# A fused diffusion block: projection weights loaded in the front, inverted blocks stored pair by pair, 24 gathered rows added on the vector engine

## The chip, the cores and the metric

One core of a Trainium2 chip runs the whole kernel in one launch. The metric is the device time in microseconds, the median over runs of the same program. Engines are named as in the profile: PE (TensorE), DVE (VectorE), ACT (ScalarE), POOL (GpSimd), SP (SyncE, which here only issues transfers).

## The reference

One layer of a diffusion backbone over 512 latent tokens of width 1024, with 256 context tokens ahead of them, all in float32:

```
hx = rms_norm(x) * (1 + sc1) + sh1           # hc likewise from the context
z  = h @ w_in                                # projection of both
RWKV-7 in two directions over 16 heads of 64, the context first; pooling over a 64-wide grid
x  = x + gt1 * rms_norm(merge(...) @ w_o)
xb = rms_norm(x) * (1 + sc2) + sh2
q  = (xb @ w_q).reshape(n, 8, 2, 128)        # 8 heads, 2 halves
sv, si = top_k(einsum(q, sub_keys), 16)      # 128 keys a half
cs, ci = top_k(all 256 sums of pairs, 16)    # 16 experts of 16384, per head
gate = softmax(cs)
act  = gelu(einsum('nhed,nd->nhe', u_emb[idx], xb))
out  = x + gt2 * rms_norm(einsum('nhe,nhed->nd', gate * act, v_emb[idx]))
```

So each token reads 8 * 16 = 128 experts, each a row of u (1024 values) and a row of v (1024 values), which lie side by side in one row of 8 KB.

## The kernel before

The kernel is a sequence of stages: front, project, pools, invert, scan, mix, peer. In each stage every engine has its own list of instructions, written out by hand, and semaphores order them. A stage is a block; when its scope closes, the function `release` (L108) clears the stage's semaphores and puts a barrier over all engines (L110). Tiles are taken from and given back to the on-chip memory with the same scopes.

**Front** (L157). SP loads the small vectors, four pieces of the modulation weights of 2 MB (`wm`), the context (1 MB) and the tokens (2 MB). PE makes the modulation vector and transposes the tokens, ACT and DVE make the modulated inputs, each split in a high and a low part (`hx_hi`, `hx_lo`, `hc_hi`, `hc_lo`).

**Projection** (L303). The weights come in tiles of 1024 x 128 (512 KB), three buffers deep (`wraw`, L312). Tiles 0 to 2 are those of the low-rank inputs, then three for each of eight pairs of heads. For each, ACT copies the high part (`high`, L474, L480), DVE subtracts it for the low part (L593), and PE multiplies three times (L91 to L93). SP's list (L384 to L462) begins with `weights(0)`, `weights(1)`, `weights(2)` (L412), then the condition, the pair vectors, the low-rank weights, and so on in an order written by hand. The pairs' results go to `pair_record` in DRAM.

**Inversion** (L1023). In two halves of four pairs each, triangular 64 x 64 blocks are inverted. DVE inverts blocks of 32, PE and ACT turn them, and then PE makes the off-diagonal corners in six rounds of 16 blocks (`corner`, L1372), which ACT copies into `xb` (L1210 to L1214, each round counted twice in `s_zc`). A pair has 24 blocks. When all twelve copies of a half are done, SP stores its four pairs (`stored`, L1113 to L1116), 768 KB each, and the block ends when the second half's stores have landed. The scan's first load of each pair (L1463) opens the next stage.

**Peer** (L2206). Four tiles of 128 tokens. A tile is worked through in eight steps, one for each head, and a step in four quarters of four experts (`GR` = 4), numbered q = 0 to 3. For each quarter n:

- POOL gathers rows of `uv_in` (u and v, 8 KB for each of 128 tokens: 1 MB a row number) into a ring of slots (L2266 to L2275). In the first tile the ring has 12 slots (`RING`), afterwards 16 (`MORE`), since the memory of the query weights is in use until then. POOL waits until PE has used what was in the slot (`s_vd`).
- DVE takes four dot products with the tokens (`dots`, L2428, L2437), each over 128 x 1024 values.
- ACT applies gelu to the four (L2346), DVE multiplies by the gate values (`gc`, L2443): this is called the coefficient product below. ACT makes four 128 x 128 diagonals from it (`dg`, L2351).
- PE multiplies each diagonal by the v half of the row, in two matmuls of 512 columns that add up in the accumulator banks (L2542 to L2550):

```
pe.wait_ge(s_dg, i + 1)
for c in range(2):
    mm = pe.matmul(acc(t, c)[:, :], dg[:, n % 2, k, :], ring(i)[...])
mm.then_inc(s_vd, 1)
```

In f32 the profile shows two passes for a matmul, so four PE instructions for a row and sixteen for a quarter.

Beside the quarters of the first tile goes the query work of heads 3 to 7: DVE's low splits of the query weights (`low`, L2403, in quarters 1 and 3), a half of a query product on PE behind each quarter of steps 0 to 4 (L2554), and the scores of a head behind quarter 0 of steps 1 to 5 (`score`, L2519, L2529). ACT copies the scores (L2329 to L2335) and takes the exponential of the next step's gates (L2197) before the gelu of quarter 1. DVE finds the best experts of later steps: `best`, `pairs` and `numbers` behind the dots of quarters 1, 2 and 3, and `gates` behind `numbers` (L2474 to L2502). ACT loads a function table before each exponential and each gelu that follows one.

`res` (L2213) is a tile of 128 x 1024 that holds the tile's result (L2458 to L2461); nothing uses it before the first tile is done.

Of the kernel before, what the change touches and what calls it, by code (L numbers as in the profile page):

```python
# [19 lines left out]
P = 128  # L20
D = 1024
# [74 lines left out]
def build(nc, x, ctx_in, c_in, gvec_in, wmod, wrow_in, wlora_in, wpair_in, pvec_in, lora_in, wz_in, wpool_in,  # L96
# [16 lines left out]
    with top:  # L113
# [16 lines left out]
        with ExitStack() as mid:  # L130
            hx_hi = sb(mid, "hx_hi", [P, KT, SEQ], F32R)
            hx_lo = sb(mid, "hx_lo", [P, KT, SEQ], F32R)
            with ExitStack() as early:
                hc_hi = sb(early, "hc_hi", [P, KT, CTX], F32R)
                hc_lo = sb(early, "hc_lo", [P, KT, CTX], F32R)
                front(nc, sb, sem, locals())
                project(nc, sb, sem, locals())
            pools(nc, sb, sem, locals())
            invert(nc, sb, sem, locals())
# [17 lines left out]
def front(nc, sb, sem, g):  # L157
# [4 lines left out]
    with ExitStack() as st:  # L162
# [23 lines left out]
        with nc.Block() as block:  # L186
            @block.sync
            def _(sp):
                sp.dma_start(gv[:, :], g["gvec_in"]).then_inc(s_gv, 16)
                for b in range(NB):  # L190
                    sp.dma_start(wm[:, b, :, :], g["wmod"][b].rearrange("p (k n) -> p k n", k=KT)).then_inc(s_w[b], 16)
                    if b == 0:
                        sp.dma_start(xt[:, 0:2, :], g["ctx_in"].rearrange("o (t p) d -> p (o t) d", p=P)).then_inc(s_xc, 16)
                        sp.dma_start(xt[:, 2:6, :], g["x"].rearrange("o (t p) d -> p (o t) d", p=P)).then_inc(s_xx, 16)

# [107 lines left out]
def project(nc, sb, sem, g):  # L303
# [7 lines left out]
    with ExitStack() as st:  # L311
        wraw = sb(st, "wraw", [P, 3, KT, P])  # L312
# [38 lines left out]
        s_w = [sem(st, f"weights{k}_loaded") for k in range(3)]  # L351
# [31 lines left out]
        with nc.Block() as block:  # L383
            @block.sync  # L384
            def _(sp):
# [26 lines left out]
                weights(0)  # L412
                weights(1)
                weights(2)
# [608 lines left out]
def invert(nc, sb, sem, g):  # L1023
# [8 lines left out]
    with ExitStack() as st:  # L1032
# [34 lines left out]
        with nc.Block() as block:  # L1067
# [20 lines left out]
            def _(sp):  # L1088
# [24 lines left out]
                def stored(b):  # L1113
                    sp.wait_ge(s_zc, 12 * b + 12)
                    for i in range(NG):
                        sp.dma_start(x_dram[NG * b + i], xb[:, NE * 2 * i:NE * 2 * i + NE * 2, :].rearrange("p u t -> p (u t)")).then_inc(s_xs, 16)  # L1116
# [1089 lines left out]
def peer(nc, st, sb, sem, g):  # L2206
# [10 lines left out]
    NS = TT * HEADS  # L2217
    own = ExitStack()
# [23 lines left out]
         "peer_std", "peer_taken", "result_made", "out_stored"))  # L2242
    s_hc = (s_hc0, s_hc1)
# [17 lines left out]
    with nc.Block() as block:  # L2261
# [48 lines left out]
        def _(act):  # L2310
# [30 lines left out]
            def gelu(n):  # L2341
# [8 lines left out]
                for k in range(GR):  # L2350
# [45 lines left out]
        def _(dve):  # L2396
# [31 lines left out]
            def dots(s, q):  # L2428
# [12 lines left out]
                if n >= 2:  # L2441
                    dve.wait_ge(s_dg, GR * (n - 1))
                dve.tensor_tensor(gc[:, n % 2, :], ge[:, GR * q:GR * q + GR], rt.pe[:, s % ICR, GR * q:GR * q + GR],  # L2443
                                  ALU.mult).then_inc(s_gc, 1)

# [61 lines left out]
        def _(pe):  # L2507
# [30 lines left out]
            for s in range(NS):  # L2538
# [3 lines left out]
                for q in range(NQ):  # L2542
                    for k in range(GR):
                        n = NQ * s + q
                        i = GR * n + k
                        pe.wait_ge(s_dg, i + 1)
# [3 lines left out]
                        mm.then_inc(s_vd, 1)  # L2550
# [70 lines left out]
```

## Time and profile before

| | |
|---|---|
| median of 3 runs | 2604.24 us (2593.76 to 2605.2) |
| the profiled execution's own time | 2607.89 us |
| its span, first to last instruction | 2606.2 us |
| mean granted TensorE clock | 0.903 of full speed |
| busy in the span: PE, DVE, ACT, POOL | 2123.5, 1677.8, 863.1, 686.7 us |
| moved by DMA | 746.24 MB, of which 536.90 MB are gathered rows |

### The profile page before, as it was taken

What the parts mean: (1) busy time and instruction counts of PE and PEld (TensorE: products, weight loads), DVE (VectorE), ACT (ScalarE), POOL (GpSimd) and SP (SyncE); (2) the same over time, 40 slices, a digit from 0 to 9 for tenths busy, and PEclk for the clock granted to TensorE, in tenths of its full rate; (3) what the DMA queues carried; (4) which work ended last, traced back from release to release, by engine and by line L of the source; (5) the groups of instructions that cost most, each with busy time, mean ns of one, the idle gap of its engine ahead of it and who ended that gap; (6) DMA issues with size and microseconds to landing.
All of it is one profiled execution on the core that took longest, in us unless ns stands there. A gap on an engine that the chain in (4) does not pass through costs nothing.

```text
span 2606.2 us, 41261 instructions
## 1 busy us (share of the span) xinstructions
PE 2123.5 (81%) x16489; PEld 1334.7 (51%) x16489; DVE 1677.8 (64%) x3530; ACT 863.1 (33%) x1701; POOL 686.7 (26%) x576
## 2 busy tenths in 40 slices
PE   6899967788688999797899987777787777877776
PEld 2777745667578888676545533333333333323332
DVE  2589995289123444355776777777777777777764
ACT  4466652455523342323323222122131222222121
POOL 0000002000012121100434445444444444444441
PEclk9899988888678999798999989898988898899898
DMA  4467752623253343053899999999999999999995
GB/s 178 142 207 255 249 197 117 240 97 135 92 190 144 105 145 104 20 200 131 359 420 420 405 396 415 418 420 420 420 421 420 420 421 420 420 420 421 422 421 208
DMA packets 135887, 746.24 MB, mean 286 GB/s; under 512 B 17904, under 2 KB 25104, under 8 KB 69136
## 3 DMA queue, kind: packets, MB, share of 16 engines
q0 software_dynamic: 73728, 536.90, 49.7%
q1 hardware_dynamic: 60816, 204.61, 21.7%
q8 instruction: 130, 2.13, 0.3%
q10 hardware_dynamic: 1152, 2.10, 0.2%
q14 instruction: 61, 0.50, 0.1%
HBM read 685.76 MB, written 57.79 MB: 285 GB/s over the span
## 4 chain that ended last, share of the span: by engine, by line
DMA 30%; PE 12%; DVE 5%; issue 3%; ACT 2%; POOL 1%; DVEq 0%; ACTq 0%; POOLq 0%
DMA uvx<-in_uv_in,ic 28%; PE bank L2548 10%; DVE junk L2437 2%; DMA uv<-in_uv_in,ic 1%; POOL uvx L2274 1%; DMA scores_dram<-later 1%; PE bank L91 1%; PE bank L93 1%; PE bank L92 1%; ACT dg L2351 1%; PE bank L2529 1%; DVE wql L2403 0%; ACT ge L2346 0%; POOL uv L2274 0%; ACT L2346 0%
## 5 line engine op out<-in xcount | busy, mean ns | idle before, releaser
L2548 PE MATMUL bank<-uv,dg 128*128 128x512 f32 x1664 | 818.9, 650 | 205.2 <-ACT dg L2351 205.2
L2548 PEld LDWEIGHTS bank<-uv,dg 128*128 128x128 f32 x1664 | 336.7, 207 | 677.1 <-issue 404.8
L2274 POOL DMA_INDIRECT uv<-in_uv_in,ic x416 | 484.1, 1164 | 621.5 <-PE bank L2548 548.4
L2437 DVE SCALAR_TENSOR_TENSOR junk<-uv,gr 128x1024 f32<-128x1024 f32 x416 | 509.8, 1225 | 182.9 <-DMA uv<-in_uv_in,ic 153.5
L2346 ACT ACTIVATE ge<-dt_ 128x4 f32<-128x4 f32 x128 | 26.3, 206 | 946.9 <-DVE junk L2437 946.9
L2548 PE MATMUL bank<-uvx,dg 128*128 128x512 f32 x384 | 192.8, 660 | 51.0 <-ACT dg L2351 51.0
L2351 ACT ACTIVATE dg<-ident,gc_ 128x128 f32<-128x128 f32 x512 | 163.7, 390 | 29.4 <-DVE gc_ L2443 29.4
L2548 PEld LDWEIGHTS bank<-uvx,dg 128*128 128x128 f32 x384 | 78.6, 210 | 165.2 <-issue 94.3
L2437 DVE SCALAR_TENSOR_TENSOR junk<-uvx,gr 128x1024 f32<-128x1024 f32 x96 | 117.7, 1226 | 60.4 <-DMA uvx<-in_uv_in,ic 57.6
L2274 POOL DMA_INDIRECT uvx<-in_uv_in,ic x96 | 115.6, 1204 | 121.7 <-PE bank L2548 112.2
L91 PE MATMUL bank<-hx_hi,wzh 128*128 128x512 f32 x160 | 71.1, 444 | 30.4 <-DVE wzl L928 19.4
L869 POOL MEMSET uu<- 128x1920 f32 x4 | 6.8, 1698 | 324.8 <-POOLq L110 324.8
L91 PE MATMUL bank<-hc_hi,wh 128*128 128x256 f32 x216 | 67.8, 314 | 23.7 <-DVE wl L593 23.7
L91 PE MATMUL bank<-hx_hi,wh 128*128 128x512 f32 x216 | 84.4, 391 | 0.0
L92 PE MATMUL bank<-hx_lo,wh 128*128 128x512 f32 x216 | 84.4, 391 | 0.0
L93 PE MATMUL bank<-hx_hi,wl 128*128 128x512 f32 x216 | 84.0, 389 | 0.0
L1528 POOL TENSOR_TENSOR lv<-lk,ec 128x1536 f32<-128x1536 f32 x8 | 22.1, 2760 | 233.0 <-PE bank L1761 233.0
L2443 DVE TENSOR_TENSOR gc_<-ge,pe_ 128x4 f32<-128x4 f32 x128 | 20.8, 163 | 80.1 <-ACT ge L2346 80.1
L1289 DVE TENSOR_TENSOR gm<-gz,gt 96x124 f32<-96x124 f32 (+15 forms) x62 | 55.0, 888 | 21.7 <-ACT gt L1186 20.6
L92 PE MATMUL bank<-hx_lo,wzh 128*128 128x512 f32 x160 | 67.1, 420 | 0.0
L93 PE MATMUL bank<-hx_hi,wzl 128*128 128x512 f32 x160 | 66.7, 417 | 0.0
L1513 POOL MEMSET mge<- 128x64 f32 x1 | 0.2, 156 | 242.0 <-POOLq L110 242.0
(348 smaller groups left out, 4049.6 us busy)
## 6 DMA issues: line engine op xcount, KB each, us to landing
pair_record<-rec SPq DMA_DIRECT2D x40, 768.0 KB, 4.3
wt<-in_wrow_in SPq DMA_DIRECT2D x32, 512.0 KB, 4.4
wraw<-in_wpair_in SPq DMA_DIRECT2D x24, 512.0 KB, 3.6
xb<-pair_record SPq DMA_DIRECT2D x16, 768.0 KB, 6.1
wm<-in_wmod SPq DMA_DIRECT2D x4, 2048.0 KB, 20.9
wz<-in_wz_in SPq DMA_DIRECT2D x32, 256.0 KB, 3.2
wraw<-in_wq_in SPq DMA_DIRECT2D x16, 512.0 KB, 7.4
uv<-in_uv_in,ic POOLq DMA_INDIRECT x416, 28.2
```

The lines of the kernel that those rows point to most:

```text
L91: tensor.matmul(out, w_hi, x_hi, start=first, stop=False)
L92: tensor.matmul(out, w_hi, x_lo, start=False, stop=False)
L93: return tensor.matmul(out, w_lo, x_hi, start=False, stop=last)
L1289: ch(dve.tensor_tensor(o, gz[:, :, 0:n, u:u + 1].broadcast_to((NU, 4, n, w)), gt[b][:, :, u:u + 1, n:HB].broadcast_to((NU, 4, n, w)), ALU. ...
L1528: pool.tensor_tensor(lv[:, :, :, :], lk[:, :, :, :], wide, ALU.mult).then_inc(s_kp, 1)
L2274: pool.indirect_dma_start(ring(i), None, g["uv_in"], bass.IndirectOffsetOnAxis(ap=ic[:, s % ICR, k:k + 1], axis=0)).then_inc(su[row_slot[i ...
L2346: act.activation(ge[:, GR * q:GR * q + GR], dt[:, GR * q:GR * q + GR], ACT.Gelu).then_inc(s_ge, 1)
L2351: act.activation(dg[:, n % 2, k, :], ident[:, :], ACT.Copy, scale=gc[:, n % 2, k:k + 1]).then_inc(s_dg, 1)
L2437: dve.scalar_tensor_tensor(junk[:, :], ring(i)[:, 0:D], 1.0, hc[:, t % 2, :], ALU.mult, ALU.mult, accum_out=dt[:, k:k + 1]).then_inc(s_ud, 1)
L2443: dve.tensor_tensor(gc[:, n % 2, :], ge[:, GR * q:GR * q + GR], rt.pe[:, s % ICR, GR * q:GR * q + GR], ALU.mult).then_inc(s_gc, 1)
L2529: mm = pe.matmul(bank[4 + t // 2][:, o:o + NKEYS], qt_[:, b, t * P:t * P + P], kt[:, 2 * h + b, :], start=True, stop=True)
L2548: mm = pe.matmul(acc(t, c)[:, :], dg[:, n % 2, k, :], ring(i)[:, D + 512 * c:D + 512 * c + 512], start=h == 0 and q == 0 and k == 0, stop= ...
```

## The change

Three edits.

1. `wraw` and its three semaphores are made in the scope around front and projection, and the three low-rank weight tiles are loaded at the end of the front's list on SP, which then waits for them before the block ends. The projection's list no longer loads them. The new scope has a release of its own.
2. `stored(b)` of the inversion waits for each pair's own rounds (2, 3, 5 and 6 of 6) and not for all.
3. In the first tile, the fourth row of quarters 1, 2 and 3 of each of the eight steps (24 rows, `SHARED`) gets no diagonal and no matmul. DVE adds its v half, times its coefficient, to `res`, straight behind the coefficient product. After the last row PE adds `res` to the accumulator with the identity, two matmuls. The count `s_vd` of a shared row is given by the next row's matmul (it counts 2), so its slot is released with that row.

```diff
--- before.py
+++ after.py
@@ -131,6 +131,8 @@
             hx_hi = sb(mid, "hx_hi", [P, KT, SEQ], F32R)
             hx_lo = sb(mid, "hx_lo", [P, KT, SEQ], F32R)
             with ExitStack() as early:
+                wraw = sb(early, "wraw", [P, 3, KT, P])
+                s_w = [sem(early, f"weights{k}_loaded") for k in range(3)]
                 hc_hi = sb(early, "hc_hi", [P, KT, CTX], F32R)
                 hc_lo = sb(early, "hc_lo", [P, KT, CTX], F32R)
                 front(nc, sb, sem, locals())
@@ -192,6 +194,11 @@
                     if b == 0:
                         sp.dma_start(xt[:, 0:2, :], g["ctx_in"].rearrange("o (t p) d -> p (o t) d", p=P)).then_inc(s_xc, 16)
                         sp.dma_start(xt[:, 2:6, :], g["x"].rearrange("o (t p) d -> p (o t) d", p=P)).then_inc(s_xx, 16)
+                for q in range(3):
+                    sp.dma_start(g["wraw"][:, q, :, :], g["wlora_in"][:, q * KT * P:(q + 1) * KT * P].rearrange(
+                        "p (k n) -> p k n", k=KT)).then_inc(g["s_w"][q], 16)
+                for q in range(3):
+                    sp.wait_ge(g["s_w"][q], 16)
 
             @block.gpsimd
             def _(pool):
@@ -309,7 +316,6 @@
     HMU, OMU, HW, HKA, OKA, HRK, KK = 0, 3, 6, 10, 11, 12, 13
     SEG = ((0, CTX), (CTX, SEQ))
     with ExitStack() as st:
-        wraw = sb(st, "wraw", [P, 3, KT, P])
         wh = sb(st, "wh", [P, 2, KT, P], F32R)
         wl = sb(st, "wl", [P, 2, KT, P], F32R)
         lw = sb(st, "lw", [P, 2, 3, P])
@@ -348,7 +354,7 @@
         bo, ga = rec[:, RC_BO:RC_GA], rec[:, RC_GA:RC_N]
         FIELDS = {"r": (RC_R, RC_A), "a": (RC_A, RC_K), "k": (RC_K, RC_B), "b": (RC_B, RC_V), "v": (RC_V, RC_EC),
                   "o": (RC_EC, RC_GA), "g": (RC_GA, RC_N)}
-        s_w = [sem(st, f"weights{k}_loaded") for k in range(3)]
+        wraw, s_w = g["wraw"], g["s_w"]
         s_lw = [sem(st, f"lora_weights{k}_loaded") for k in range(2)]
         s_st = {f: sem(st, f"record_{f}_stored") for f in FIELDS}
         (s_pv, s_c, s_vec, s_hi, s_lo, s_z, s_zc, s_sh, s_zs, s_li, s_gi, s_l0, s_lt, s_af, s_ld, s_ex, s_sq, s_n2, s_mx, s_ln, s_rn,
@@ -409,9 +415,6 @@
                         sp.wait_ge(s_dot, m - MR + 1)
                     sp.dma_start(wt[:, m % MR, :], g["wrow_in"][m]).then_inc(s_wt[m % MR], 16)
 
-                weights(0)
-                weights(1)
-                weights(2)
                 sp.dma_start(cond[:, :], g["c_in"].broadcast_to((P, D))).then_inc(s_cb, 16)
                 sp.dma_start(pva[:, :, :], g["pvec_in"].rearrange("j p v -> p j v")).then_inc(s_pv, 16)
                 lora_weights(0)
@@ -1111,8 +1114,9 @@
                     sp.dma_start(gb_dram[j], yb[:, j % 2, :]).then_inc(s_bs[j % 2], 16)
 
                 def stored(b):
-                    sp.wait_ge(s_zc, 12 * b + 12)
                     for i in range(NG):
+                        last = (NE * 2 * (i + 1) - 1) // 16
+                        sp.wait_ge(s_zc, 12 * b + 2 * (last + 1))
                         sp.dma_start(x_dram[NG * b + i], xb[:, NE * 2 * i:NE * 2 * i + NE * 2, :].rearrange("p u t -> p (u t)")).then_inc(s_xs, 16)
 
                 pair(0)
@@ -2215,6 +2219,9 @@
     GR = 4
     NQ = TOPK // GR
     NS = TT * HEADS
+    SHARED = [i for i in range(SLOTS) if i % GR == GR - 1 and i // GR % NQ]
+    shared = lambda i: i in SHARED
+    diagonals = lambda i: i - sum(x < i for x in SHARED)
     own = ExitStack()
     rt = Router(own, sb)
     wh = sb(own, "wqh", [P, 2, KT, P], F32R)
@@ -2240,6 +2247,7 @@
          "iota_made", "best_found", "numbers_set", "gates_shifted", "gates_exp", "dve_chain_p", "u_used", "gelu_done",
          "coefficients", "diagonal_made", "v_used", "h2_loaded0", "h2_loaded1", "x2_loaded", "peer_squares", "peer_ms",
          "peer_std", "peer_taken", "result_made", "out_stored"))
+    s_add = sem(st, "shared_added")
     s_hc = (s_hc0, s_hc1)
     s_sl = [sem(st, f"scores_loaded{k}") for k in range(SCR)]
     acc = lambda t, n: bank[(0, 6)[t % 2] + n]
@@ -2347,7 +2355,7 @@
                 act.wait_ge(s_gc, n + 1)
                 if n >= 2:
                     act.wait_ge(s_vd, GR * (n - 1))
-                for k in range(GR):
+                for k in range(GR - shared(GR * n + GR - 1)):
                     act.activation(dg[:, n % 2, k, :], ident[:, :], ACT.Copy, scale=gc[:, n % 2, k:k + 1]).then_inc(s_dg, 1)
 
             def squares(t):
@@ -2439,9 +2447,18 @@
                 n = NQ * s + q
                 dve.wait_ge(s_ge, n + 1)
                 if n >= 2:
-                    dve.wait_ge(s_dg, GR * (n - 1))
+                    dve.wait_ge(s_dg, diagonals(GR * (n - 1)))
                 dve.tensor_tensor(gc[:, n % 2, :], ge[:, GR * q:GR * q + GR], rt.pe[:, s % ICR, GR * q:GR * q + GR],
                                   ALU.mult).then_inc(s_gc, 1)
+                i = GR * n + GR - 1
+                if shared(i):
+                    dve.wait_ge(s_gc, n + 1)
+                    c = gc[:, n % 2, GR - 1:GR]
+                    if SHARED.index(i):
+                        dve.wait_ge(s_add, SHARED.index(i))
+                        dve.scalar_tensor_tensor(res, ring(i)[:, D:2 * D], c, res, ALU.mult, ALU.add).then_inc(s_add, 1)
+                    else:
+                        dve.tensor_scalar(res, ring(i)[:, D:2 * D], c, None, ALU.mult).then_inc(s_add, 1)
 
             def mean(t):
                 dve.wait_ge(s_ssq, 2 * t + 2)
@@ -2543,11 +2560,18 @@
                     for k in range(GR):
                         n = NQ * s + q
                         i = GR * n + k
-                        pe.wait_ge(s_dg, i + 1)
+                        if shared(i):
+                            pe.wait_ge(s_add, SHARED.index(i) + 1)
+                            if i == SHARED[-1]:
+                                for c in range(2):
+                                    mm = pe.matmul(acc(t, c)[:, :], ident[:, :], res[:, 512 * c:512 * c + 512], start=False, stop=True)
+                                mm.then_inc(s_vd, 1)
+                            continue
+                        pe.wait_ge(s_dg, diagonals(i) + 1)
                         for c in range(2):
                             mm = pe.matmul(acc(t, c)[:, :], dg[:, n % 2, k, :], ring(i)[:, D + 512 * c:D + 512 * c + 512],
                                            start=h == 0 and q == 0 and k == 0, stop=h == HEADS - 1 and q == NQ - 1 and k == GR - 1)
-                        mm.then_inc(s_vd, 1)
+                        mm.then_inc(s_vd, 2 if shared(i - 1) and i - 1 != SHARED[-1] else 1)
                     if q == 0 and 1 <= s and s + 2 < HEADS:
                         score(s + 2)
                     if s + 3 < HEADS:
```

## Rows read from the trace of the kernel before

**Rows 1.** Page: DMA rate in GB/s, 40 slices of the span

```profile
GB/s 178 142 207 255 249 197 117 240 97 135 92 190 144 105 145 104 20 200 131 359 420 420 405 396 415 418 420 420 420 421 420 420 421 420 420 420 421 422 421 208
```

**Rows 2.** First tile's window: busy us by engine, PEclk, DMA share, GB/s

```profile
1270.00:1560.00 290.00, 262.82 (x753) 137.90 (x754) 222.36 (x553) 78.58 (x191) 124.23 (x108) 0.97 1.00 412
```

**Rows 3.** Waits of 1270 to 1560: us in total, times, longest

```profile
DVE junk L2437 <- DMA uv<-in_uv_in,ic: 1.2, 1, 1.2
```

**Rows 4.** Windows of the first tile, columns as in rows 2

```profile
1460.00:1480.00 20.00, 17.78 (x50) 9.12 (x49) 15.76 (x41) 5.88 (x14) 7.27 (x6) 1.00 0.97 380
...
1500.00:1520.00 20.00, 15.64 (x43) 7.51 (x43) 12.66 (x38) 7.00 (x16) 6.22 (x7) 0.83 0.89 340
```

**Rows 5.** Timeline of POOL: start, length, operation, idle before it

```profile
1511.13 0.94 POOL L2274 DMA_INDIRECT uv<-in_uv_in,ic  x1 [9.49 <-PE bank L2548]
```

**Rows 6.** Timeline of DVE: coefficient products of steps 2 to 5

```profile
1375.38 0.16 DVE L2443 TENSOR_TENSOR gc_<-ge,pe_ 128x4 f32<-128x4 f32 x1 [7.96 <-ACT ge L2346]
...
1385.97 0.16 DVE L2443 TENSOR_TENSOR gc_<-ge,pe_ 128x4 f32<-128x4 f32 x1 [0.27 <-ACT ge L2346]
...
1394.53 0.17 DVE L2443 TENSOR_TENSOR gc_<-ge,pe_ 128x4 f32<-128x4 f32 x1 [0.27 <-ACT ge L2346]
...
1405.57 0.16 DVE L2443 TENSOR_TENSOR gc_<-ge,pe_ 128x4 f32<-128x4 f32 x1 [0.27 <-ACT ge L2346]
...
1418.86 0.16 DVE L2443 TENSOR_TENSOR gc_<-ge,pe_ 128x4 f32<-128x4 f32 x1 [7.96 <-ACT ge L2346]
...
1481.87 0.16 DVE L2443 TENSOR_TENSOR gc_<-ge,pe_ 128x4 f32<-128x4 f32 x1 [0.27 <-ACT ge L2346]
...
1491.84 0.16 DVE L2443 TENSOR_TENSOR gc_<-ge,pe_ 128x4 f32<-128x4 f32 x1 [0.27 <-ACT ge L2346]
```

**Rows 7.** Timeline of PE: groups of four gathered rows (sixteen passes)

```profile
1386.62 7.13 PE L2548 MATMUL bank<-uv,dg 128*128 128x512 f32 x16 [0.66 <-ACT dg L2351]
...
1396.40 7.03 PE L2548 MATMUL bank<-uv,dg 128*128 128x512 f32 x16
...
1406.23 7.13 PE L2548 MATMUL bank<-uv,dg 128*128 128x512 f32 x16
...
1493.40 7.03 PE L2548 MATMUL bank<-uv,dg 128*128 128x512 f32 x16
```

**Rows 8.** Start of projection: timelines of SP, ACT; window 40 to 50

```profile
70.61 1.43 SPq L393 DMA_DIRECT2D wraw<-in_wlora_in  x3
...
74.77 1.06 ACT L480 ACTIVATE wh<-wraw 128x1024 fp32r<-128x1024 f32 x1 [6.16 <-DMA wraw<-in_wlora_in]
...
40.00:50.00 10.00, 9.23 (x24) 1.86 (x22) 1.36 (x2) 0.00 (x0) 0.00 (x0) 1.00 0.00 0
```

**Rows 9.** Timeline of DVE at the same place

```profile
70.66 0.81 DVE L709 TENSOR_SCALAR vl<-gv 128x3 f32<-128x3 f32 x1 [1.14 <-PEq L110]
```

**Rows 10.** End of inversion: timelines; DMA issues (count, KB, us to landing)

```profile
696.90 1.20 ACT L1213 ACTIVATE xb<-bank 32x512 f32<-32x512 f32 x2 [0.54 <-PE bank L1380]
...
698.62 1.20 ACT L1213 ACTIVATE xb<-bank 32x512 f32<-32x512 f32 x2 [0.51 <-PE bank L1380]
...
699.84 3.05 SPq L1116 DMA_DIRECT2D x_dram<-xb  x4
...
710.32 0.32 SPq L1463 DMA_DIRECT2D lv<-pair_record  x1
...
pair_record<-rec SPq DMA_DIRECT2D x40, 768.0 KB, 4.3
...
x_dram<-xb SPq DMA_DIRECT2D x8, 768.0 KB, 6.1
```

**Rows 11.** DVE's dots in 1270 to 1560: durations in ns, min/median/max

```profile
L2437 DVE SCALAR_TENSOR_TENSOR junk<-uv,gr x108: 1217/1225/1227, 1277.2 to 1557.5; 128x1024 f32<-128x1024 f32 x108
```

**Rows 12.** Timeline of PE: groups that began after an idle

```profile
1283.38 7.13 PE L2548 MATMUL bank<-uv,dg 128*128 128x512 f32 x16 [2.08 <-ACT dg L2351]
...
1317.26 8.80 PE L2548 MATMUL bank<-uv,dg 128*128 128x512 f32 x16 [3.91 <-ACT dg L2351]
```

## The prediction

> **What bounds the kernel now.** I read the page's slices first. The GB/s line [rows 1] climbs to about 420 in slice 20 and stays there to slice 38: from 1260 us on the kernel gathers expert rows, and nothing but DMA rate sets the pace of the three later tiles. The first tile (1270 to 1560) is the stretch that the third part of the change edits, and its windows [rows 2] show three resources nearly used up together: DMA share 1.00, PE 262.82 of 290 us, DVE 222.36. Such a balance doesn't say who leads, so next come the waits of that stretch [rows 3]: DVE waited for a gathered row once, for 1.2 us. The engines therefore set the pace there, and DMA, though full, only kept up. Twice it did not stay full: 380 GB/s at 1460 to 1480 and 340 at 1500 to 1520 [rows 4], so some (1-380/420)*20 + (1-340/420)*20 = 5.7 us of transfer time were lost, the second time while POOL stood 9.49 us waiting for PE to free a slot [rows 5]. At that point the DMA queue had run dry. Every later delay of the engines before 1511 comes out as idle DMA, and idle DMA is never won back.
>
> Which engine leads in the first tile? DVE's coefficient products, one for each group of four rows, mark the time [rows 6]. From quarter 1 of step 2 to quarter 1 of step 3 they start at 1375.38, 1385.97, 1394.53, 1405.57 and 1418.86: a period of 43.48 for 16 rows. From the second to the fourth each product comes after 0.27 us of idle; the fifth comes after 7.96 idle. That last stretch of 13.29 us is a chain through the others: diagonals, PE's group, score, ACT's copies and two table loads, gelu. So the loop is 30.19 of DVE work in a row plus 13.29 of PE and ACT. PE has next to no slack either: its groups start at 1386.62, 1396.40 and 1406.23 and take 7.13 [rows 7], and the last started 0.66 after its product, as one that finds PE free does (1386.62 against 1385.97). Both paths were about 30 us long.
>
> **The change, part by part.**
>
> *First weights in the front.* Before, SP issues the three weight loads at 70.61, and ACT's first split starts at 74.77 after 6.16 us of waiting for them [rows 8]. PE's first product waits behind that split. In the front the loads queue behind the four 2 MB ones; in 40 to 50 us DMA moves nothing [rows 8], and nothing else is issued until 70.61, so 1.5 MB land long before the block ends near 69.5. The three added waits on SP cost nothing, since SP has nothing behind them but the block's end. After the barrier ACT can start at about 70.65: -4.1 us. DVE's first instruction ran at 70.66 [rows 9], so it is no later bound. The issues behind the removed ones (condition, pair vectors, lora, five pair weights) each come 1.4 us earlier relative to the block. Bounds: -4.1, or -3.0 if one split (1.06) has to wait for something else. I take -4.1.
>
> *An added release.* The weights' semaphores live in an outer scope, so after the projection there is a second clearing and barrier. A single crossing with a block's end in it cost DVE 1.14 us [rows 9]. The extra one lies between 0 and 1.14; it lacks the block's end, so I take 0.8.
>
> *Blocks stored pair by pair.* The last two corner copies end at 696.90+1.20 = 698.10 and 699.82; all four stores are issued from 699.84, and the scan's first load is at 710.32 [rows 10]. With the change pairs 0, 1 and 2 leave after rounds 1, 2 and 4, the third at 698.1, the fourth still at 699.84. One 768 KB record store of the same size lands 4.3 us after issue [rows 10], and the scan's load follows the last landing by about 1.1 as above: 699.9+4.3+1.1 = 705.3, that is -5.0. By transfers alone three of 1.87 us (0.786 MB at 420 GB/s) leave the end: -5.6; if the fourth lands after the 6.1 us that was the stores' own median: -3.2. I take -5.0. For the first half SP reaches the stores only behind a weight piece that comes after all its corners: nothing.
>
> *24 rows on DVE.* PE loses two matmuls (four passes) for each, 7.13/4 = 1.78 us, less one such set for adding the sum at the end. DVE gains an operation on 128x1024 f32: the same kind ran in 1.225 us [rows 11], with some 0.08 to the next, so 1.3. (The first has one tensor operand and could be shorter: 0.6 us at most.) Each stands directly behind a coefficient product, ahead of everything else that DVE has: best, pairs, numbers, and the next four dots. Three of them fall between the product of quarter 1 and that of the next quarter 0: DVE's 30.19 becomes 34.1. PE's saving in the same place helps nothing, as DVE is then the longer path, and the group with k=0..3 of quarter 0, which is what the 13.29 contains, keeps its four rows. PE's own new wait (on the sum) is hidden: the add ends 1.3 us after the product, while PE has three rows of 1.78 before it. ACT makes three diagonals for four, off the path.
>
> Steps 0 to 4 lie before the point at 1511 where DMA ran dry: 15 adds, 19.5 us. Step 5's product of quarter 0 came at 1491.84 and its PE group at 1493.40 [rows 6, 7], 0.9 later than its usual 0.65: that slack is taken first, -0.9. The adds of steps 5 to 7 I cost at nothing: step 5 follows the dry point and POOL refills the queue, and they have no splits for the query weights: DVE's row is then 30.19-2*1.22+3.9 = 31.7 us, a split costed as the other operations of 128x1024, and with four more dots and a gelu about 38, under the 40 that 16 rows (16.8 MB) take at 420 GB/s. If that cover is gone, step 5 adds 3.9.
>
> TensorE's clock. PE now finishes quarter 3 and its share of the query after 9.83-1.78 = 8.05 us, while the next product comes after 11.04+1.3 = 12.34: an idle of 4.3 us that wasn't there. Groups after an idle are in the rows [rows 12]: after 2.08 us the group took 7.13, after 3.91 it took 8.80. The nearest to 4.3 is the slow one, so the quarter-0 groups of steps 2, 3 and 4, which are on the loop, grow by 1.67 each: +5.0. (Step 1's was slow already; step 5's idle, 9.97+1.3-8.05 = 3.2, lies between the rows, I leave it out.) Bounds 0 and, if a whole group ran at half rate, 3*7.13 = 21.4.
>
> *Slot release.* A shared row's slot is now released with the next group's first row, some 5 us later, and POOL's gathers queue behind it. The long dip before quarter 1 isn't touched, since quarter 0 has no shared row. I take 0; bounds 0 and one row's transfer, 2.5.
>
> Sum: 19.5 - 0.9 + 5.0 = +23.6 in the first tile, -4.1 + 0.8 - 5.0 = -8.3 elsewhere, together **+15.3**. The profiled execution took 2607.89, so 2623.2 against its own time; the median of three was 2604.24, 3.7 below, so I forecast 2619.5, say **2619**.
>
> **The rivals** (on the median's basis).
> - *No clock penalty* (2614.5, +10.3): the same loop, but the idle is too short to cost anything. The row at 2.08 speaks for it, the one at 3.91 against.
> - *A deep fall of the clock* (2636 at 21.4 instead of 5.0). The group after 3.91 us of idle was only a quarter slower, which speaks against. The Trainium skill, "TensorE: Matmul & The Clock Gate", section on HAM oscillation, says that a TensorE that idles between bursts falls to half clock and starts every burst slow. By that rule each new idle would be paid each time; the trace agrees, 8.80 against 7.13.
> - *DMA hides it* (2596, -8.3): the queue is full to 1460, and if slots in flight absorb the longer loop only the two small savings are left. Against it: the queue was dry at 1511 already.
> - *PE was the bound* (2590, -14.0): then a step gets 5.3 us shorter, the two dips of 5.7 us close, and DMA is full throughout. It decides if DVE has 1.3 us to spare in each quarter, that is if the products come no later than PE ends its former group. For it: PE's 262.82 busy of 290, more than DVE's. Against: the unbroken DVE row between the products.
> - *The moves save nothing* (weights or last store as late as before): +8.3 on the first, a late other load or the last store's own landing; then 2628.
>
> **How the numbers follow.** Less than 0.5% (13 us) can't be told from no change here. Chances: forecast 0.42, no clock penalty 0.21, deep fall or late slots or savings that fail 0.11, hidden by DMA 0.13, PE the bound 0.13. Of the forecast some 0.31 is slower by over 13 us, of the second 0.05, of the third 0.10: slower 0.46. PE the bound: faster 0.12. The rest, 0.42, is the same. The forecast's own range is 2611 to 2628 (one slow group more or less, step 5's 3.9, the slots' 2.5, the stores from -5.6 to -3.2). The range of all cases, 8 in 10, is 2595 to 2630.
>
> **What would show it.** ACT's first projection split at about 70.65, PE's first at 73; the scan's first load about 9 us earlier than 710.32, less the release. In the first tile the products' period 47 us or more instead of 43.5, DVE busy without a break from quarter 1 to the next quarter 0, PE idle 4 us before quarter 0 and that group at 8.8; GB/s below 420 in every step from 1300 on, and 420 unbroken behind. I am wrong if the period stays 43.5 with DMA full, or if DVE waits for gathered rows in steps 1 to 4.

## The result, and the profile after

The changed kernel took **2620.94 us** (median of 7 runs, 2614.54 to 2634.09), the kernel before 2602.19 in the same session (7 runs, 2593.76 to 2605.2). The ratio is **1.0065, 95% interval 1.0043 to 1.0088**: slower by over 0.5% more likely than not, near the 2619 that was forecast. The profiled execution took 2627.58 us.

The page's slices come first, as in [rows 1]. Then windows of the first tile (us, and for PE, PEld, DVE, ACT and POOL busy us with the number of instructions; PEclk, DMA share, GB/s):

```profile
span 2625.9 us, 41123 instructions
...
PEclk8899988889589998798898988899999999988898
...
GB/s 201 123 207 248 253 197 112 262 73 134 126 207 104 143 104 83 106 161 155 421 357 363 352 382 399 418 421 420 420 420 420 420 420 420 421 420 421 421 421 212
```

```profile
1300.00:1320.00 20.00, 12.59 (x35) 6.45 (x34) 12.90 (x27) 2.91 (x7) 5.58 (x6) 0.74 0.89 353
...
1360.00:1380.00 20.00, 18.44 (x59) 10.01 (x58) 9.74 (x28) 6.92 (x13) 7.60 (x8) 0.94 0.91 352
1380.00:1400.00 20.00, 16.30 (x45) 8.50 (x44) 18.38 (x36) 3.81 (x10) 7.18 (x7) 0.91 0.84 323
1400.00:1420.00 20.00, 15.81 (x50) 8.71 (x49) 11.89 (x26) 3.70 (x10) 8.79 (x8) 0.83 1.01 417
...
1480.00:1500.00 20.00, 16.31 (x43) 8.20 (x41) 18.14 (x44) 2.87 (x9) 7.13 (x7) 0.91 0.74 283
...
1520.00:1540.00 20.00, 15.12 (x24) 5.94 (x24) 18.07 (x44) 2.38 (x8) 7.83 (x7) 0.76 1.00 384
```

From 1300 us on the rate is below 420 in nearly every stretch, in slices 20 to 25; from slice 26 it is 420 without a break. Over 1300 to 1660 the rates come to 39 us of transfer time lost (the sum of (1 - GB/s / 420) * 20 over the windows, a window above 420 counting as none); counted in the same way from 40 us after the start of the last stage the kernel before lost 7.6. Next to nobody waited for these transfers. In the waits of 1258 to 1600 (total, times, longest), POOL waited for PE to free slots, and DVE for a gathered row only three times, all behind 1590:

```profile
POOL uv L2282 <- PE bank L2572: 195.1, 56, 12.8
...
PE bank L2572 <- ACT dg L2359: 82.5, 24, 7.4
...
DVE junk L2445 <- DMA uv<-in_uv_in,ic: 2.7, 3, 1.3
```

DVE's timeline answers [rows 6]: the coefficient products of quarters 1, 2, 3, 0 and the next 1, with the added operations, whose target the trace names `xt`, the name that the tile `res` has there.

```profile
1373.49 0.16 DVE L2451 TENSOR_TENSOR gc_<-ge,pe_ 128x4 f32<-128x4 f32 x1 [9.39 <-ACT ge L2354]
1373.69 1.28 DVE L2459 SCALAR_TENSOR_TENSOR xt<-uv,gc_,xt 128x1024 f32<-128x1024 f32 x1
...
1385.41 0.16 DVE L2451 TENSOR_TENSOR gc_<-ge,pe_ 128x4 f32<-128x4 f32 x1 [0.27 <-ACT ge L2354]
...
1395.29 0.17 DVE L2451 TENSOR_TENSOR gc_<-ge,pe_ 128x4 f32<-128x4 f32 x1 [0.27 <-ACT ge L2354]
...
1407.70 0.16 DVE L2451 TENSOR_TENSOR gc_<-ge,pe_ 128x4 f32<-128x4 f32 x1 [0.27 <-ACT ge L2354]
...
1423.54 0.16 DVE L2451 TENSOR_TENSOR gc_<-ge,pe_ 128x4 f32<-128x4 f32 x1 [10.51 <-ACT ge L2354]
```

The row from quarter 1 to quarter 0 is 34.21 us long (30.19 before), unbroken, and the chain back to quarter 1 took 15.84 (13.29 before): a period of 50.05 against 43.48. PE's groups answer [rows 7, 12]:

```profile
1359.43 8.56 PE L2572 MATMUL bank<-uv,dg 128*128 128x512 f32 x16 [4.19 <-ACT dg L2359]
...
1408.35 9.69 PE L2572 MATMUL bank<-uv,dg 128*128 128x512 f32 x16 [4.19 <-ACT dg L2359]
...
1506.15 8.59 PE L2572 MATMUL bank<-uv,dg 128*128 128x512 f32 x16 [3.00 <-ACT dg L2359]
```

The idle of 4.2 us stands before quarter 0, and the group behind it takes 8.56 or 9.69 and not 7.13.

The two savings, in the timelines of SP, ACT and PE. The projection answers [rows 8], the end of the inversion [rows 10]:

```profile
72.81 0.33 SPq L418 DMA_DIRECT2D cond<-in_c_in  x1
...
72.83 2.00 ACT L483 ACTIVATE wh<-wraw 128x1024 fp32r<-128x1024 f32 x2 [2.03 <-PEq L110]
...
689.80 9.29 SPq L1120 DMA_DIRECT2D x_dram<-xb  x4
...
697.25 0.26 PE L1384 MATMUL bank<-xb,xy 32*32 32x32 f32 x2 [1.75 <-issue]
...
697.55 1.20 ACT L1217 ACTIVATE xb<-bank 32x512 f32<-32x512 f32 x2 [2.48 <-PE bank L1384]
...
703.02 0.32 SPq L1467 DMA_DIRECT2D lv<-pair_record  x1
```

ACT splits 0.02 us after SP's first issue of the projection, not 4.16. (Both start 2.2 us later than before, since the front took longer; see the last section.) The last corner copy ends at 698.75 and the scan's first load follows 4.27 later; before it was 710.32 - 699.82 = 10.50. But that copy itself had waited 2.48 us for PE (0.51 in [rows 10]), and PE had stood for 1.75 us with nothing that the profile shows ahead of its last two matmuls.

### The profile page after: what moved, and what is told of

Same layout as the page of the kernel before. It is cut to its first block, busy times and chain, and to the rows that moved or that the text cites. A ratio compares the mean times of both kernels' runs of the same rounds, so it can differ in the third digit from the quotient of the medians.

```text
span 2625.9 us, 41123 instructions
## 1 busy us (share of the span) xinstructions
PE 2068.9 (79%) x16397; PEld 1307.8 (50%) x16397; DVE 1707.9 (65%) x3554; ACT 855.0 (33%) x1677; POOL 676.7 (26%) x576
## 4 chain that ended last, share of the span: by engine, by line
DMA 28%; PE 10%; DVE 9%; issue 4%; ACT 2%; POOL 1%; DVEq 0%; ACTq 0%
DMA uv<-in_uv_in,ic 28%; PE bank L2572 9%; DVE junk L2445 4%; DMA scores_dram<-later 1%; DVE xt L2459 1%; POOL uv L2282 1%; DVE wql L2411 1%; ACT dg L2359 0%; ACT ge L2354 0%; PE bank L2546 0%; DVE gc_ L2451 0%; PE bank L91 0%; PE bank L93 0%; PE bank L92 0%; ACT L2354 0%
## 5 line engine op out<-in xcount | busy, mean ns | idle before, releaser
L2572 PE MATMUL bank<-uv,dg 128*128 128x512 f32 x1568 | 779.0, 654 | 283.6 <-ACT dg L2359 282.4
L2572 PEld LDWEIGHTS bank<-uv,dg 128*128 128x128 f32 x1568 | 318.8, 209 | 734.5 <-issue 420.2
L2282 POOL DMA_INDIRECT uv<-in_uv_in,ic x416 | 476.1, 1145 | 669.5 <-PE bank L2572 576.3
L2572 PE MATMUL bank<-uvx,dg 128*128 128x512 f32 x384 | 179.6, 623 | 55.7 <-ACT dg L2359 55.7
L2359 ACT ACTIVATE dg<-ident,gc_ 128x128 f32<-128x128 f32 x488 | 156.6, 390 | 29.4 <-DVE gc_ L2451 28.5
L91 PE MATMUL bank<-hx_hi,wzh 128*128 128x512 f32 x160 | 71.0, 443 | 29.6 <-DVE wzl L931 18.9
L91 PE MATMUL bank<-o_hi,wqh 128*128 128x512 f32 x128 | 58.9, 460 | 4.7 <-DVE wql L2411 4.7
```

The source lines that it names most:

```text
L91: tensor.matmul(out, w_hi, x_hi, start=first, stop=False)
L2282: pool.indirect_dma_start(ring(i), None, g["uv_in"], bass.IndirectOffsetOnAxis(ap=ic[:, s % ICR, k:k + 1], axis=0)).then_inc(su[row_slot[i ...
L2359: act.activation(dg[:, n % 2, k, :], ident[:, :], ACT.Copy, scale=gc[:, n % 2, k:k + 1]).then_inc(s_dg, 1)
```

## The experiments

The tables give for each kernel the median, the median of the kernel before in the same session, the ratio with its 95% interval, and lengths in the profiled execution: of a stage, from POOL's first instruction behind one barrier to that behind the next; of the last stage also the transfer time lost, counted as above in 21 windows of 20 us from 40 us after its start. The front and the pools stage are not in the tables. What was expected of the first four kernels:

> The kernel before, once more, to see how far the stages of an unchanged kernel differ between executions. In the two profiles at hand the stretch from the scan to the start of the gathers took 506.8 us before and 501.1 us after, though nothing there was changed, and the front ended 2.2 us later after. If that is chance, this profile gives stages that lie as far from the first profile of before; if the change did it, they agree with it to within 1 us: front 70.6, scan and mixing 506.8, from the gathers' start to the end 1389.

> Only the first two parts: the first weights in the front and the stores pair by pair; the experts as before. My sum: 8.3 us faster than before (ratio 0.9968): -4.1 from the weights, -5.0 to -6.2 from the stores, up to +0.8 from the second release. The rival that the moves save nothing: within 2 us of before. If the unchanged scan stage also got shorter because of the change, as the two profiles would have it, it is 13 us faster (0.995).

> The first two parts, and DVE makes its 24 additions beside PE, which keeps all its rows (the sum goes to a tile that nobody uses). If DVE's row of work sets the step's period, each addition costs its 1.3 us whatever PE does: period about 47.4, the first tile some 19 to 22 us longer than in the kernel with the first two parts alone, without the slow groups of PE. If PE was the bound, as the rival has it, nothing is added here, and the period stays near 43.5.

> The change without the additions on DVE: PE drops 23 rows (the output lacks them), no engine takes them up. If PE was the bound, the step's period falls by up to 5.3 us and the time is some 14 us below before. If DVE's row is the bound, the period stays 43.5 or grows by what PE's idles cost in its clock: quarter-0 groups between 7.13 and 8.8 us, period 43.5 to 45, time between 8 us below before and no change.

| kernel | median | before | ratio | projection | inversion | scan, mix | last stage | lost |
|---|---|---|---|---|---|---|---|---|
| before | 2602.19 | | | 325.8 | 245.3 | 506.8 | 1389.1 | 7.6 |
| the change | 2620.94 | 2602.19 | 1.0065 [1.0043, 1.0088] | 321.8 | 240.7 | 501.1 | 1421.8 | 39.1 |
| before_again | 2599.61 (one run) | 2600.67 | | 325.6 | 245.1 | 498.4 | 1389.1 | 7.5 |
| moves_only | 2590.64 | 2600.67 | 0.9963 [0.9940, 0.9985] | 322.2 | 241.0 | 486.8 | 1389.4 | 6.8 |
| moves_dve | 2609.64 | 2600.67 | 1.0036 [1.0015, 1.0058] | 322.2 | 241.3 | 493.5 | 1410.0 | 28.0 |
| pe_only | 2594.87 | 2600.67 | 0.9982 [0.9955, 1.0009] | 322.6 | 241.0 | 486.0 | 1399.9 | 19.3 |

**before_again** is the kernel before, profiled once more, to see what repeats. The last stage repeats to a tenth; the scan and mix stage, which no kernel here changes, took 507 and then 498, and 486 in moves_only. A difference between single profiles is therefore read stage by stage. And in all kernels of the tables here the last stage less the lost transfer time is 1381 to 1383 us: **that stage is 1382 plus what DMA loses.**

**moves_only** has edits 1 and 2 without edit 3. Projection is 3.5 to 3.7 us shorter than in the two profiles of before, inversion 4.1 to 4.3, the last stage unchanged; timed, 10 us faster, with an interval of 4 to 16. The savings are real, and in these two stages of nearly the size forecast. The interval holds both the 8.3 of the sum and the 13 of the rival in the expectation.

**moves_dve** adds DVE's operations and takes no row from PE, which only waits for each addition:

```diff
--- moves_only
+++ moves_dve
@@ coefficients, as in the change @@
+                        dve.scalar_tensor_tensor(res, ring(i)[:, D:2 * D], c, res, ALU.mult, ALU.add).then_inc(s_add, 1)
@@ PE, in every row of the first tile @@
                         pe.wait_ge(s_dg, i + 1)
+                        if shared(i):
+                            pe.wait_ge(s_add, SHARED.index(i) + 1)
```

Its products of quarter 1, 0 and 1 and the PE group between them:

```profile
1361.48 0.16 DVE L2450 TENSOR_TENSOR gc_<-ge,pe_ 128x4 f32<-128x4 f32 x1 [7.96 <-ACT ge L2353]
...
1395.88 0.16 DVE L2450 TENSOR_TENSOR gc_<-ge,pe_ 128x4 f32<-128x4 f32 x1 [0.27 <-ACT ge L2353]
...
1409.16 0.16 DVE L2450 TENSOR_TENSOR gc_<-ge,pe_ 128x4 f32<-128x4 f32 x1 [7.96 <-ACT ge L2353]
```

```profile
1396.53 7.13 PE L2566 MATMUL bank<-uv,dg 128*128 128x512 f32 x16 [1.18 <-ACT dg L2358]
```

DVE's row is 34.40 us, the rest 13.28 as before, the period 47.68. The last stage grew by 20.6 us against moves_only, the timed median by 19.0. So DVE's row alone lengthens the loop, by the length of the additions, and DMA hides none of it: the rivals "DMA hides it" and "PE was the bound" both fall here.

**pe_only** drops the matmuls and diagonals of 23 of the 24 rows and adds nothing on DVE; those rows are missing from its output.

```diff
--- the change
+++ pe_only
-    SHARED = [i for i in range(SLOTS) if i % GR == GR - 1 and i // GR % NQ]
+    SHARED = [i for i in range(SLOTS - 1) if i % GR == GR - 1 and i // GR % NQ]
...
-                i = GR * n + GR - 1
-                if shared(i):
...
-                            pe.wait_ge(s_add, SHARED.index(i) + 1)
```

```profile
1337.38 10.18 PE L2558 MATMUL bank<-uv,dg 128*128 128x512 f32 x16 [2.86 <-ACT dg L2359]
...
1384.43 8.83 PE L2558 MATMUL bank<-uv,dg 128*128 128x512 f32 x16 [2.41 <-ACT dg L2359]
```

With less work on PE and nothing more on any engine the last stage became 10.5 us longer than in moves_only. DVE's row stayed 30.24. In steps 2 to 4 the quarter-0 group was slow, behind an idle of 2.4 to 2.9 us that the dropped matmuls had opened: relief of an engine that is not the bound made its next burst slower. The periods of steps 0 to 4 explain 7.7 of the 10.5 us. The rest fits the late release of slots, which this kernel shares with the change (see release_by_add). The timed medians are only 4.2 us apart, with overlapping intervals.

> The changed kernel once more, on the same chip as the three below. The stretch from the start of the gathers' stage to the end was 1389.1, 1389.1 and 1389.4 us in the two profiles of before and in that of the first two parts alone, so it repeats to some tenths; I expect 1421 to 1423 here (1421.8 in the first profile), and a ratio of 1.0065 against before.

> The change, but POOL takes a shared row's slot as soon as DVE has added the row, and no longer with the next group's first matmul. My prediction put the late release at 0: then the last stage stays at 1421.8 us. The rival: without additions, PE's dropped rows alone lengthened the stage by 10.5 us, of which the longer steps 1 to 4 explain 7.5; if the rest is the late release, the stage gets 3 us shorter, 1418 to 1419, with the products' period unchanged at 48 to 50.

> The first two parts, and one row of quarter 0 in steps 1 to 5 goes to DVE, added in the 8 us in which DVE waits for the gelu of quarter 1; quarters 1 to 3 as before. If the period is DVE's row of work plus the chain over PE's quarter 0, it falls by one row of PE, 1.78, to 41.7, until DMA sets it at about 43.4 (steps 1 to 3) and 41.5 (step 4); the dips after 1460 close in part, and the last stage takes 1384 to 1387 instead of 1389.2. If PE in general or DVE's load in general was the bound, it is 1389 or longer.

> As the one before with two rows of quarter 0 in each of steps 1 to 5. The chain loses 3.56 us, the loop 39.9, so DMA sets the pace from step 1: the last stage takes 1383 to 1386 us, the whole 13 us less than before (ratio 0.995). If the longer wait costs PE its clock, quarter-1 groups or quarter-0 groups of 8.8 appear and the stage is no shorter than with one row.

| kernel | median | before | ratio | projection | inversion | scan, mix | last stage | lost |
|---|---|---|---|---|---|---|---|---|
| after_again | 2621.60 | 2602.56 | 1.0092 [1.0058, 1.0126] | 322.3 | 241.4 | 486.5 | 1422.7 | 40.0 |
| release_by_add | 2616.85 | 2602.56 | 1.0062 [1.0040, 1.0085] | 321.5 | 241.1 | 510.8 | 1419.6 | 36.4 |
| quarter0_one | 2591.14 | 2602.56 | 0.9950 [0.9927, 0.9973] | 321.4 | 241.2 | 500.3 | 1387.6 | 5.3 |
| quarter0_two | 2591.99 | 2602.56 | 0.9953 [0.9931, 0.9976] | 322.1 | 240.5 | 501.1 | 1388.4 | 5.0 |

**after_again** is the changed kernel once more. Its last stage is within 0.9 us of the first profile's, its scan and mix 14.6 us shorter.

**release_by_add** frees a shared row's slot as soon as DVE's addition has read it:

```diff
--- the change
+++ release_by_add
-                    pool.wait_ge(s_vd, row_prev[i] + 1)
+                    if shared(row_prev[i]):
+                        pool.wait_ge(s_add, SHARED.index(row_prev[i]) + 1)
+                    else:
+                        pool.wait_ge(s_vd, row_prev[i] + 1)
```

The last stage is 2.2 and 3.1 us shorter than in the two profiles of the change, and the lost transfer time 2.7 and 3.6 less. The periods of steps 0 to 5 add up to 287.1 us, against 286.6 and 287.2 in those two profiles, so the gain is not one of the loop or of PE's slow groups. Timed the two kernels' intervals overlap, so this rests on one profile's stage, which repeats to within 1 us. The late release cost some 2.7 us, where the prediction had 0.

**quarter0_one** moves the work to where DVE waits anyway: one row of quarter 0 in steps 1 to 5, added behind the next quarter's dots, released by the addition; quarters 1 to 3 stay whole on PE.

```diff
--- the change
+++ quarter0_one
-    SHARED = [i for i in range(SLOTS) if i % GR == GR - 1 and i // GR % NQ]
+    SHARED = [TOPK * s + k for s in range(1, 6) for k in (GR - 1,)]
...
+                for k in range(GR):
+                    i = GR * (n - 1) + k
+                    if i >= 0 and shared(i):
...
+                            dve.scalar_tensor_tensor(res, ring(i)[:, D:2 * D], c, res, ALU.mult, ALU.add).then_inc(s_add, 1)
                 dve.wait_ge(s_ge, n + 1)
```

```profile
1347.29 0.16 DVE L2464 TENSOR_TENSOR gc_<-ge,pe_ 128x4 f32<-128x4 f32 x1 [0.27 <-ACT ge L2357]
...
1352.53 1.28 DVE L2458 SCALAR_TENSOR_TENSOR xt<-uv,gc_,xt 128x1024 f32<-128x1024 f32 x1
1358.86 0.16 DVE L2464 TENSOR_TENSOR gc_<-ge,pe_ 128x4 f32<-128x4 f32 x1 [5.04 <-ACT ge L2357]
...
1389.40 0.16 DVE L2464 TENSOR_TENSOR gc_<-ge,pe_ 128x4 f32<-128x4 f32 x1 [0.27 <-ACT ge L2357]
```

The same operation of 1.28 us now lies in a wait: from 1347.29 to 1358.86 are 11.57 us where [rows 6] have 13.29, since the group on the chain is three rows long. The period is 42.1 us, DVE's row 30.5, and the two dips of [rows 4] are gone. Now DMA is the bound, DVE waited for gathered rows 22 times in 1258 to 1600 (21.5 us), and so the stage gains only 1.8 us on moves_only; one dip at the border of the first two tiles is left. With both savings its ratio is the lowest here: **0.9950 [0.9927, 0.9973]** against the kernel before. It can't be told from moves_only by its time (the intervals overlap). Only the stage speaks for it, and it just missed the 1384 to 1387 expected.

**quarter0_two** has two such rows a step (`for k in (GR - 2, GR - 1)`). The stage is the same within 0.8 us, as it would be with nothing left to gain before DMA; the 1383 to 1386 expected was missed.

> The change, and PE multiplies each shared row once more into a bank that nobody reads, where its matmuls stood before: DVE's additions and the late release of slots stay, PE's load is that of the kernel before. If the change's last stage (1421.8 and 1422.7 us) is the sum of the additions (1410.0 with them alone), the late release (2.7) and PE's slow groups, the groups of quarter 0 take 7.1 us again, the period is 47.7, and the stage takes 1412 to 1413 us: PE doing more makes it 9 us faster. If the slow groups cost nothing on their own, it stays at 1422.

> The first two parts alone, but in the inversion only pairs 0 and 1 are stored early, pairs 2 and 3 when all corners are done. In every profile with four early stores PE stood idle 1.2 to 1.5 us, waiting for nothing that the profile shows, before its last two matmuls of the corners, and the last corner copy came 1.7 us later than without. If transfers in flight hold up PE's own instruction fetch, there is no such idle here, as DMA is quiet by then, and the last corner copy starts 1.7 us after the one before it; the inversion then takes about 241, as with four early (1.7 less for the copy, 1.9 more for a second store behind it). If the idle has another cause, it stays, and the stage takes about 243.

| kernel | median | before | ratio | projection | inversion | scan, mix | last stage | lost |
|---|---|---|---|---|---|---|---|---|
| warm | 2617.05 | 2599.16 | 1.0062 [1.0031, 1.0094] | 322.7 | 241.2 | 497.0 | 1413.4 | 32.2 |
| two_early | 2593.39 (one run) | 2599.16 | | 322.4 | 243.3 | 495.4 | 1391.5 | 8.6 |

**warm** is the change, but PE still does the matmuls of the shared rows, into a bank that nobody reads:

```diff
--- the change
+++ warm
                                 mm.then_inc(s_vd, 1)
+                            else:
+                                for c in range(2):
+                                    pe.matmul(bank[6 + c][:, :], ident[:, :], ring(i)[:, D + 512 * c:D + 512 * c + 512], start=True, stop=True)
                             continue
```

Its quarter-0 group of step 3, and two windows at its start, beside the same windows of the change:

```profile
1402.76 7.13 PE L2575 MATMUL bank<-uv,dg 128*128 128x512 f32 x16 [0.97 <-ACT dg L2359]
```

```profile
1402.80:1404.80 2.00, 2.00 (x5) 1.02 (x6) 1.85 (x4) 2.00 (x5) 0.00 (x0) 1.00 1.00 422
1404.80:1406.80 2.00, 2.00 (x6) 0.83 (x5) 1.83 (x3) 0.21 (x1) 1.78 (x1) 1.00 1.01 422
```

```profile
1408.40:1410.40 2.00, 2.00 (x3) 0.97 (x4) 1.85 (x4) 2.00 (x5) 0.00 (x0) 0.50 1.02 430
1410.40:1412.40 2.00, 2.00 (x4) 0.83 (x3) 1.84 (x3) 0.21 (x1) 0.00 (x0) 0.50 1.01 422
1412.40:1414.40 2.00, 2.00 (x4) 0.72 (x3) 0.63 (x2) 0.00 (x0) 1.69 (x2) 0.72 1.01 422
1414.40:1416.40 2.00, 2.00 (x6) 0.95 (x5) 0.00 (x0) 0.00 (x0) 1.62 (x2) 1.00 0.99 385
```

In the change the group starts at a granted clock of 0.50 (1.2 GHz) and comes back to 1.00 (2.4 GHz) within its course: 2.0 + 2.0 + 2.0*(1-0.72)/0.5 = 5.1 us at half rate, which costs half of that, 2.6, and that is 9.69 - 7.13. In warm, with matmuls up to 0.97 us before, it is 1.00 throughout. More work on PE made the last stage 8.4 and 9.3 us shorter than in the two profiles of the change, near the 1412 to 1413 expected. Its median isn't told apart from the change's by the intervals; the stage tells it.

**two_early** asks why the corners ended late. It is moves_only with pairs 2 and 3 of each half stored only after all rounds:

```diff
--- moves_only
+++ two_early
-                        sp.wait_ge(s_zc, 12 * b + 2 * (last + 1))
+                        sp.wait_ge(s_zc, 12 * b + 2 * (last + 1) if i < 2 else 12 * b + 12)
```

```profile
697.00 0.26 PE L1384 MATMUL bank<-xb,xy 32*32 32x32 f32 x2 [1.75 <-issue]
```

The inversion is 2.2 us longer than in moves_only, as more is stored at its end, but PE's stop before its last two matmuls is still there. DMA was busy shortly before it and moved nothing in it:

```profile
692.00:694.00 2.00, 2.00 (x84) 2.00 (x81) 0.00 (x0) 1.33 (x3) 0.00 (x0) 0.50 0.99 393
695.00:697.00 2.00, 0.26 (x9) 0.12 (x6) 0.00 (x0) 0.00 (x0) 0.00 (x0) 0.50 0.00 0
```

So transfers under way at that moment do not hold PE up; the cause of the stop stays open.

## Why the forecast number was met, and where its steps were not

| term | forecast | measured | from |
|---|---|---|---|
| weights | -4.1 | -4.1 | ACT's split 0.02 and not 4.16 behind SP's first issue |
| added release | +0.8 | +0.1 to +0.6 | projection -3.5 to -4.0 in the change and moves_only, less -4.1 |
| stores | -5.0 | -4.1 to -4.3 | inversion, moves_only against before and before_again |
| 15 additions, less PE's slack | +18.6 | +20.6 | last stage, moves_dve against moves_only |
| clock | +5.0 | +8.4 to +9.3 | last stage, the change against warm |
| slot release | 0 | +2.2 to +3.1 | last stage, the change against release_by_add |
| last stage together | +23.6 | +32.7 to +33.7 | the change against before |

**What bounds the first tile.** Right. DVE's row set the pace, DMA was full without hiding anything, and 15 of the additions came out one for one: row 34.21 for the 34.1 forecast. moves_dve shows it alone, pe_only shows that PE was not the bound.

**The additions, too small by 2.** From step 0 to step 4 the periods of moves_dve are 18.9 us longer than those of moves_only, for 18.6 forecast; each operation took 1.28 us. What is missing came later: steps 5 to 7 were costed at nothing, but step 5's period grew from 33.8 to 37.6, and step 6's fell by only 1.6 (39.1 to 37.5). In the change the windows behind 1520 stayed under 420 too (384 at 1520 to 1540). That the queue had no backlog left after dips in every step is a likely reason; it was not tried by itself.

**The clock, too small by about 4.** The mechanism is right, its size was off. Three groups at +1.67 were taken from the one slow row. Measured were +1.4, +2.6 and +1.4, and there was a fourth, step 5's, after 3.00 us of idle (8.59, +1.5), which the sum had left out; step 1's, slow before already, was 1.0 slower than in warm. The periods of steps 0 to 4 are 1.1, 1.4, 2.6, 1.5 and 1.3 longer than in warm, 7.9 of the 8.4 to 9.3. In the second profile of the change the groups of steps 2 to 5 came out at +2.7, +1.5, +2.6 and +1.7, and the group that took 8.80 after 3.91 us of idle [rows 12] took 9.98 after the same idle in before_again: one row does not give the size. The rival of a deep fall wasn't it: the half rate lasted a part of each group.

The Trainium skill ("TensorE: Matmul & The Clock Gate", HAM oscillation) says that a TensorE that idles long enough between bursts starts every burst at half clock. In the first profile of the change the trace agrees: the quarter-0 groups of steps 0 to 7 all start at 0.50, behind idles of 3.00 us and more. It did not hold everywhere: in before_again a group behind 3.11 us of idle took 7.13 us at 1.00, and there the measurement decides.

**The slot release, 0 for some 2.7.** This step failed. The argument was that the long dip stands before quarter 1 and quarter 0 has no shared row. But with the longer loop the rate fell below 420 in nearly every window, not only in that dip, so a late slot can count in any step. The 2.2 to 3.1 measured are the size of the upper bound given, 2.5.

**The stores, 0.7 to 0.9 short.** From the last copy to the scan's load 6.2 us were saved, more than forecast; 1.75 us were given back by PE's stop ahead of its last matmuls, which no row of before showed.

**Why 2619 was met all the same.** The stages that the edits touch cost 33 - 8 = +25 us in the profiles, not +15.3. The timed difference was 2602.19 * 0.0065 = 17 us (11 to 23) in the first session and 24 (15 to 33) in the second. The two profiled executions themselves lie 19.7 apart: the last stage +32.7, projection -4.0, inversion -4.6, and in the stages that no experiment separates the front +2.2, the pools -0.9, scan and mix -5.8. So the sign and the range held, and the closeness of the number is luck.

Scan and mix took 486 to 511 us over the profiles, and its length goes with TensorE's granted clock: 486 to 487 us in the three profiles with 0.92, 493 to 501 in the seven with 0.90 or 0.91, 507 and 511 in the two with 0.88. The stage in the profile of before, then in the second profile of the change (columns as in [rows 2]):

```profile
710.31:1217.12 506.81, 433.10 (x9152) 386.63 (x9152) 205.09 (x416) 165.25 (x298) 68.77 (x35) 0.88 0.37 131
```

```profile
702.66:1189.16 486.50, 414.76 (x9152) 370.37 (x9152) 204.69 (x416) 164.63 (x298) 68.80 (x35) 0.92 0.38 137
```

With the same matmuls PE was busy for 18.3 us less, of the 20.3 that the stage was shorter. What decides the clock there was not tried, and the kernel before has only two profiles. By their ratios all nine timed comparisons (two of them of the change) came out lower than the differences in projection, inversion and last stage of their profiles add up to, by 1 to 8 us. So a further gain of the moves in the stages left out, as in the expectation of moves_only, is not excluded. "No clock penalty" and "the moves save nothing" are refuted by warm and moves_only.

## What to carry to other kernels

Before moving work from a busier engine to a less busy one, find the row of work that sets the period and look where the target engine waits: 1.3 us inside DVE's unbroken row cost 1.3 us, the same 1.3 us in its wait for gelu cost nothing. When an engine off the bound is relieved, look at its longest idle and at the burst behind it, for a slower clock can take back more than the relief. Where a stage is bound by transfers, add up the transfer time lost: here the stage was 1382 us plus that sum, to within 1.5 us, which tells more than any busy share. And before a difference of a few us is put down to an edit, look at the stages that the edit does not touch: here one of them varied by 25 us with the granted clock.

## What the runs showed that was not expected

- TensorE's clock did not go by the length of the idle alone. Groups took 7.13 after 2.08 us [rows 12], after 1.18 (moves_dve) and even after 3.11 (before_again), 8.83 after 2.41 and 10.18 after 2.86 (pe_only), and 8.83 after only 1.98 for quarter-2 groups of moves_dve, off the loop, in which the granted clock fell (0.65, then 0.50 in the first 4 us); yet 8.56 after 4.19 and 8.59 after 3.00 in the change. What PE had done before the idle differs between them; which part of it decides was not tried.
- The front took 70.5 to 71.0 us in six profiles and 72.5 to 73.3 in six, the changed kernel once on either side. From 20 to 30 us the granted clock was 1.00 in the six short ones and 0.83 or 0.66 in the six long ones. Both profiles of the kernel before are short ones; that the added loads have no part in it is not shown.
- PE stopped 0.9 to 1.75 us with no wait shown, ahead of the last two corner matmuls, in all ten profiles with early stores, and not in the two of the kernel before.
